# Experts of a sparse FFN: down products two chunks behind the gate-up products, three buffers

## The diff under test

TensorE's order becomes gate-up 0, 1, 2, down 0, gate-up 3, down 1, and so on to gate-up 7, then down 5 between the transposes, then down 6 and down 7. The split down weights (wdh, wdl) and the split activations (ath, atl) get a third buffer each, and the waits for free buffers follow. In tiles under 256 tokens VectorE splits the gate-up weights of chunk 2 ahead of the activation of chunk 0, and the down weights of chunk 0 behind it.

```diff
--- before.py
+++ after.py
@@ -2179,7 +2179,7 @@
 
 
 
-    RAW = 4
+    RAW, DOWN = 4, 3
     G3 = LARGE // P
     B6 = 2 * G3
     with ExitStack() as ctx:
@@ -2188,7 +2188,7 @@
         wg = [t_.sb(f"wg{r}", [P, KD, 2, P]) for r in range(RAW)]
         wd = [t_.sb(f"wd{r}", [P, D]) for r in range(RAW)]
         wgh, wgl = ([t_.sb(f"{n}{z}", [P, KD, 2, P], F32R) for z in range(2)] for n in ("wgh", "wgl"))
-        wdh, wdl = ([t_.sb(f"{n}{z}", [P, D], F32R) for z in range(2)] for n in ("wdh", "wdl"))
+        wdh, wdl = ([t_.sb(f"{n}{z}", [P, D], F32R) for z in range(DOWN)] for n in ("wdh", "wdl"))
         nxt, cur = (t_.sb(n, [P, G3, 2], I32) for n in ("nxt", "cur"))
         lim = t_.sb("lim", [P, 1], I32)
         pos, inside = (t_.sb(n, [P, G3]) for n in ("pos", "inside"))
@@ -2198,7 +2198,7 @@
         bin_, bgu = (t_.sb(n, [P, 2 * NF]) for n in ("bin", "bgu"))
         bd = t_.sb("bd", [P, D])
         t1, sg, t2, t4, at = ([t_.sb(f"{n}{z}", [P, LARGE]) for z in range(2)] for n in ("t1", "sg", "t2", "t4", "at"))
-        ath, atl = ([t_.sb(f"{n}{z}", [P, LARGE], F32R) for z in range(2)] for n in ("ath", "atl"))
+        ath, atl = ([t_.sb(f"{n}{z}", [P, LARGE], F32R) for z in range(DOWN)] for n in ("ath", "atl"))
         part = [[t_.sb(f"part{j}{z}", [P, HALF]) for z in range(2)] for j in range(2)]
         y = t_.sb("y", [P, G3, D])
         down = [t_.ps(f"d{n}") for n in range(B6)]
@@ -2398,7 +2398,7 @@
                         pe.wait_ge(act_ready, 2 * NF * i + 2 * f + 2)
                         if f == 0:
                             pe.wait_ge(y_ready, B6 * i + B6)
-                    z = f % 2
+                    z = f % DOWN
                     for h in range(2):
                         if stacked(g, size):
 
@@ -2419,20 +2419,21 @@
                     gate_up(i, 0, size)
                     for f in range(1, NF):
                         gate_up(i, f, size)
-                        if f < NF - 1:
+                        if 2 <= f < NF - 1:
                             for g in range(ng):
-                                down_product(i, f - 1, g, ng, size)
+                                down_product(i, f - 2, g, ng, size)
                     pe.wait_ge(g_in, 16 * G3 * i + 32 * G3)
                     for g in range(ng):
-                        down_product(i, NF - 2, g, ng, size)
+                        down_product(i, NF - 3, g, ng, size)
                         if g < 2:
                             read = NF * i + NF - (1 if four_banks(size) and g == 0 else 0)
                             pe.wait_ge(gate_read if two_halves(size) else sig, read)
                             pe.wait_ge(gu_read, read)
                         turn(i + 1, 2 * g, 2 * ng, size)
                         turn(i + 1, 2 * g + 1, 2 * ng, size)
-                    for g in range(ng):
-                        down_product(i, NF - 1, g, ng, size)
+                    for f in (NF - 2, NF - 1):
+                        for g in range(ng):
+                            down_product(i, f, g, ng, size)
 
                 pe.wait_ge(g_in, 16 * G3)
                 for b in range(B6):
@@ -2457,7 +2458,7 @@
                     if free is not None:
                         act.wait_ge(down_mm, free)
                     act.wait_ge(wd_in[f % RAW], 16 * (NF // RAW) * i + 16 * (f // RAW) + 16)
-                    act.activation(wdh[f % 2][:, :], wd[f % RAW][:, :], ACT.Copy).then_inc(wdh_ready, 1)
+                    act.activation(wdh[f % DOWN][:, :], wd[f % RAW][:, :], ACT.Copy).then_inc(wdh_ready, 1)
 
                 def save_x(i, nb, size=LARGE):
                     for b in range(nb):
@@ -2501,7 +2502,7 @@
                         di, nf = divmod(f + 2, NF)
                         split_gate_up(i + di, nf, 2 * NF * i + 2 * f + 2)
                         di, nf = divmod(f + 1, NF)
-                        split_down(i + di, nf, NF * i + f + 1)
+                        split_down(i + di, nf, NF * i + NF if f == NF - 1 else NF * i + max(1, f))
                         if f < before:
                             scale(i, f, before)
 
@@ -2558,7 +2559,7 @@
 
                     dve.wait_ge(b_ready, i + 1)
                     for f in range(NF):
-                        z = f % 2
+                        z, d = f % 2, f % DOWN
                         if two_halves(size):
                             add_halves(f, 0, t1[z][:, w], gate_read)
                             add_halves(f, 1, t2[z][:, w], gu_read)
@@ -2567,7 +2568,9 @@
                             dve.wait_ge(gu_mm, 2 * NF * i + 2 * f + 2)
                             tsc(t2[z][:, w], gu[1][:, w], bgu[:, NF + f:NF + f + 1], LIMIT + 1.0, ALU.add,
                                 ALU.min).then_inc(gu_read, 1)
-                        if f == 0:
+                        if f == 0 and four_banks(size):
+                            split_gate_up(NF * i + 2, 0, 2)
+                        elif f == 0:
                             split_down(NF * i, 0, 0)
                         dve.wait_ge(gu_read, NF * i + f + 1)
                         if two_halves(size):
@@ -2577,23 +2580,26 @@
                         dve.wait_ge(sig, NF * i + f + 1)
                         dve.wait_ge(prod, NF * i + f + 1)
                         chain(stt(at[z][:, w], sg[z][:, w], GATE_LIMIT, t4[z][:, w], ALU.min, ALU.mult))
-                        if f:
-                            dve.wait_ge(down_mm, NF * i + f)
-                        chain(dve.tensor_copy(ath[z][:, w], at[z][:, w]))
+                        if f >= DOWN:
+                            dve.wait_ge(down_mm, NF * i + f - 1)
+                        chain(dve.tensor_copy(ath[d][:, w], at[z][:, w]))
                         if stacked(nb // 2 - 1, size):
                             for a, b, t, c in ((0, tail, atl, 0), (tail, size, ath, P // 2)):
-                                tt(t[z][:, a + c:b + c], at[z][:, a:b], ath[z][:, a:b].bitcast(F32),
+                                tt(t[d][:, a + c:b + c], at[z][:, a:b], ath[d][:, a:b].bitcast(F32),
                                    ALU.subtract).then_inc(act_ready, 1)
                         else:
-                            tt(atl[z][:, w], at[z][:, w], ath[z][:, w].bitcast(F32), ALU.subtract).then_inc(act_ready, 2)
+                            tt(atl[d][:, w], at[z][:, w], ath[d][:, w].bitcast(F32), ALU.subtract).then_inc(act_ready, 2)
                         if f == NF - 1:
                             take_biases(i + 1)
                             save_x(i + 1, nb, size)
-                        split_gate_up(NF * i + f + 2, z, (f + 2) % RAW)
+                        if f == 0 and four_banks(size):
+                            split_down(NF * i, 0, 0)
+                        else:
+                            split_gate_up(NF * i + f + 2, z, (f + 2) % RAW)
                         if f == NF - 1:
                             add_bias(i, nb, size)
                         else:
-                            split_down(NF * i + f + 1, 1 - z, (f + 1) % RAW)
+                            split_down(NF * i + f + 1, (f + 1) % DOWN, (f + 1) % RAW)
 
                 def add_bias(i, nb, size):
                     dve.wait_ge(bd_in, 16 * i + 16)
```

## The program it belongs to

```python
def moe_ffn(h, w_router, b_router, w_gu, b_gu, w_down, b_down):
    # top-4-of-32 routing; xs = the rows of h sorted by expert
    ...
    gu = lax.ragged_dot(xs, w_gu, sizes) + b_gu[e_sorted]
    x_glu = jnp.minimum(gu[:, :D_FF], SWIGLU_LIMIT)
    x_lin = jnp.clip(gu[:, D_FF:], -SWIGLU_LIMIT, SWIGLU_LIMIT)
    act = x_glu * jax.nn.sigmoid(SWIGLU_ALPHA * x_glu) * (x_lin + 1.0)
    out = lax.ragged_dot(act, w_down, sizes) + b_down[e_sorted]
    out = out * gates.reshape(-1)[order][:, None].astype(out.dtype)
    y = jnp.zeros_like(t).at[tok].add(out)
```

## Baseline

| | before |
|---|---|
| median of 3 runs | 4856.6 us (4851.29 to 4858.19) |
| profiled execution, its time | 4848.43 us |
| profiled execution, its span | 4846.8 us |
| TensorE matmuls busy | 4687.4 us (97%) |
| TensorE weight loads busy | 4097.8 us (85%) |
| VectorE busy | 2774.3 us (57%) |
| ScalarE busy | 1913.8 us (39%) |
| 4500 to 4550 us (tiles of 160): TensorE, VectorE busy | 48.52, 42.82 us |

### Its profile

How to read it: one execution, slowest core, us unless ns; L and a number is a source line. 1 busy time by engine, 2 the same in 40 slices (tenths; PEclk the granted TensorE clock), 3 DMA queues, 4 the chain that set the end, 5 groups by cost and what they waited for, 6 DMA issues and landing times.

```text
span 4846.8 us, 75346 instructions
## 1 busy us (share of the span) xinstructions
PE 4687.4 (97%) x26296; PEld 4097.8 (85%) x26296; DVE 2774.3 (57%) x5766; ACT 1913.8 (39%) x3133; POOL 684.9 (14%) x711
## 2 busy tenths in 40 slices
PE   8999999999889999999799999999999999999997
PEld 7888888788679987787799999999988888898886
DVE  4343333111356677555555566666667777778886
ACT  4212112111136672233333333343445555555554
POOL 0000000232212001123001101111111111111111
PEclk9999999999999999999899999999999999999998
DMA  4322222322444445543445546556566666777776
GB/s 140 111 70 81 72 80 83 117 89 90 158 176 145 134 168 182 169 139 122 174 148 191 195 154 211 192 187 208 191 216 226 217 211 226 250 252 252 255 269 238
DMA packets 261986, 822.71 MB, mean 170 GB/s; under 512 B 39801, under 2 KB 70772, under 8 KB 224245
## 3 DMA queue, kind: packets, MB, share of 16 engines
q1 hardware_dynamic: 228632, 714.76, 41.0%
q0 software_dynamic: 28304, 87.76, 7.8%
q10 hardware_dynamic: 4829, 17.31, 1.0%
HBM read 661.14 MB, written 163.88 MB: 170 GB/s over the span
## 4 chain that ended last, share of the span: by engine, by line
PE 45%; DMA 3%; issue 1%; DVE 1%; ACT 1%; POOL 0%; POOLq 0%; DVEq 0%; ACTq 0%; SPq 0%
PE ex_d L2411 13%; PE ex_g L2388 10%; PE ex_g L2390 8%; PE ex_g L2384 6%; PE ex_d L2384 2%; PE ex_d L2406 2%; PE ex_g L2365 1%; PE ex_d L2390 1%; DMA out<-ex_y,ex_cur 1%; DMA ex_xg<-h_d,ex_nxt 1%; DMA ex_nxt<-slots_d 1%; ACT ex_wgh L2453 0%; PE ex_d L2365 0%; DVE ex_wdl L2533 0%; DVE ex_y L2608 0%
## 5 line engine op out<-in xcount | busy, mean ns | idle before, releaser
L2390 PE MATMUL ex_g<-ex_x,ex_wgl 128*128 128x256 f32 (+12 forms) x3456 | 982.8, 284 | 0.0
L2388 PE MATMUL ex_g<-ex_x,ex_wgh 128*128 128x288 f32 (+5 forms) x3584 | 759.4, 304 | 1.4 <-DVE ex_x L2545 1.4
L2390 PEld LDWEIGHTS ex_g<-ex_x,ex_wgl 128*128 128x128 f32 x3456 | 652.5, 189 | 4.3
L2527 DVE TENSOR_TENSOR ex_wgl<-ex_wg,ex_wgh 128x2048 fp32r<-128x2048 f32 x274 | 626.6, 2287 | 42.4 <-ACT ex_wgh L2453 42.2
L2453 ACT ACTIVATE ex_wgh<-ex_wg 128x2048 fp32r<-128x2048 f32 x274 | 523.5, 1911 | 303.6 <-PE ex_g L2390 276.3
L2388 PEld LDWEIGHTS ex_g<-ex_x,ex_wgh 128*128 128x128 f32 x3584 | 594.9, 188 | 11.2 <-DVE ex_x L2545 1.8
L2384 PE MATMUL ex_g<-ex_x,ex_wgh 128*128 128x512 f32 (+6 forms) x1664 | 526.8, 374 | 1.0 <-DVE ex_t L2557 1.0
L493 PE MATMUL prj_p<-prj_wh,prj_hh 128*128 128x512 f32 x1280 | 500.7, 391 | 1.4 <-DVE prj_hl L620 1.4
L493 PE MATMUL prj_p<-prj_wh,prj_hl 128*128 128x512 f32 x1280 | 499.1, 390 | 0.0
L493 PE MATMUL prj_p<-prj_wl,prj_hh 128*128 128x512 f32 x1280 | 498.9, 390 | 0.0
L2411 PE MATMUL ex_d<-ex_wdh,ex_ath 128*128 128x512 f32 x992 | 400.9, 404 | 24.5 <-DVE ex_ath L2585 12.9
(11 more groups left out here) (419 smaller groups left out, 8772.4 us busy)
## 6 DMA issues: line engine op xcount, KB each, us to landing
ex_wg<-in_w_gu SPq DMA_DIRECT2D x276, 1024.0 KB, 5.3
ex_wd<-in_w_down SPq DMA_DIRECT2D x276, 512.0 KB, 6.4
qkv_d<-prj_o SPq DMA_DIRECT2D x144, 256.0 KB, 2.0
wo_spare<-qkv_d SPq DMA_DIRECT2D x40, 768.0 KB, 4.3
prj_raw<-in_w_in SPq DMA_DIRECT2D x109, 256.0 KB, 3.4
ex_bd<-in_b_down SPq DMA_DIRECT2D x34, 512.0 KB, 8.6
gate_d<-prj_o SPq DMA_DIRECT2D x64, 256.0 KB, 2.0
mix_ring<-gate_d SPq DMA_DIRECT2D x32, 512.0 KB, 4.1
```

The costliest lines, as they stand in the source:

```text
L2388: pe.matmul(out[:, 0:size], h[:, k, j, :], x[:, k, 0:size], start=(k == 0 and x is xh), stop=False)
L2390: last = pe.matmul(out[:, 0:size], l[:, k, j, :], xh[:, k, 0:size], start=False, stop=(k == KD - 1))
L2527: tt(flat(wgl[z][:, :, :, :]), flat(wg[r][:, :, :, :]), flat(wgh[z][:, :, :, :]).bitcast(F32), ALU.subtract).then_inc(wgl_ready, 1)
```

## On the chip

The kernel now needs 0.65% more time.

| | before | changed |
|---|---|---|
| median | 4856.6 us (4851.29 to 4864.95, 6 runs) | 4888.6 us (4877.98 to 4900.74, 6 runs) |
| profiled execution, its time | 4848.43 us | 4879.48 us |
| profiled execution, its span | 4846.8 us | 4877.8 us |
| TensorE matmuls busy | 4687.4 us (97%) | 4699.4 us (96%) |
| VectorE busy | 2774.3 us | 2777.2 us |

Ratio 1.0065, 95% interval 1.005 to 1.008: the changed kernel is slower by 0.65%.

A forecast was written before the change was run, and what follows sets the result against it. TensorE was taken to set the pace in the experts, with almost nothing to gain. Terms of 12 + 15 + 10 less 9 us of overlap made 28 us more: 4885 us, range 4854 to 4915.

The forecast's parts named there:

- TensorE had little to gain: In the experts, TensorE sets the pace; it waits 12.9 us for activations, the most the change can remove, and 11.7 us for gathered rows.
- a few tenths each: Tiles over 256 columns were to lose a few tenths of a us each.
- Tiles of 256 tokens stand at gate-up 2 for their PSUM bank: 12 us: At gate-up 2, TensorE stands 2.1 us in 6 tiles until VectorE has read gate-up 1's bank: 12 us.
- Tiles under 256 tokens lose by VectorE's late splits: 15 us net: In 14 tiles, VectorE's split waits for ScalarE's copy and chunk 3's split is delayed: 1 to 1.5 us each, about 15 us net.
- 3.1 us at gate-up 2: In tiles under 256 columns, gate-up 2 can start at about 4490.8 us; TensorE had stood from 4487.7 to 4489.5 us already.
- The gathered rows cost 10 us more: At a tile's gathered rows, wanted about 2.3 us earlier, five waiting tiles lose about 2 us more each: 10 us.
- 9 us of overlap between the terms: Over the whole kernel, 9 us is taken off the sum of 12, 15 and 10 us as overlap.
- The opposite case: VectorE runs ahead, new stalls only replace time at the gather, all 12.9 us are saved: 4844 us; chance of faster 0.15.

## Looking back

### Why the prediction held, and where its steps missed

The prediction was 4885 us, 28 us more than before; the median is 4888.6 us, 32 us more. The main cause: at the start of a tile TensorE now goes from gate-up 1 straight to gate-up 2, and VectorE is not ready for it: gate-up products wait 38.7 us in the changed kernel's trace and 1.0 us in the one before. With only this part of the new order, and the end of the tile as before, the kernel took 4890.5 us, which is all of the loss (ratio 1.0069 against 1.0065 for the whole change). With the third buffers alone it took 4855.1 us beside 4853.2 us before. The prediction named these stalls and their causes. That its total came out so close is in part luck, as the steps show.

- **TensorE had little to gain.** Right. It waited 12.9 us in all for activations, and this wait vanished. It vanished as well with only the new end of a tile, the start being as before, so the lag at the start isn't what was needed for it. The 14 tiles of more than 256 tokens took 1229.3 us before and 1229.2 us after: nothing waited there that a longer lag could free. Their own price, "a few tenths each" in the prediction, was zero.
- **Tiles of 256 tokens stand at gate-up 2 for their PSUM bank: 12 us.** The mechanism was right, the size a little low. The wait is 2.03 us, and the gap between matmuls is 2.19 us over the usual one. The tiles took 430.7 instead of 414.0 us, 16.7 us more; two of the six cost another 1.5 us each through a lower clock. With a second pair of banks for the odd chunks the tiles took 414.5 us, and the kernel 4873.0 us, 16 us less than the changed one. The wait itself answers to a rule that the Trainium skill states in "PSUM — Partial Sum Buffer", section "PSUM bank collisions raise a hardware error": the chip does not hold back an engine that touches a bank in use by another, so software must. This case shows the price of that wait; no run here shows a collision.
- **Tiles under 256 tokens lose by VectorE's late splits: 15 us net.** The kind of stall was right, its place and size in part wrong. The prediction had 3.1 us at gate-up 2 (4487.7 to 4490.8 us; by its rows the stop begins at 4489.54 less 1.90, 4487.64 us) and left the one at gate-up 3 without a number. Measured were 0.91 us at gate-up 2 and 1.85 us at gate-up 3 in a tile of 160 tokens, 2.8 us together, against 1.90 us at the first down product before. The 3.1 us took the start of ScalarE's copy from the old trace, 7.30 us after the tile's start. With the new order at the start alone that still held, and gate-up 2 waited 3.19 us; in the changed kernel the new end of the tile before brings the copy to 5.02 us, which the prediction didn't count. For all 14 of these tiles with everything in it, the trace shows 15.8 us more (5.4 in the five of 240 to 208, 10.4 in the nine smaller ones). Part of this loss is made by the split that was brought forward. With VectorE's old order there a tile of 160 tokens waits 1.83 us at its start, and the kernel took 4878.1 us, a ratio of 1.0042 against 1.0065 with intervals that just overlap.
- **The gathered rows cost 10 us more.** This step missed in size. The waits for them were 6.2 us in four tiles after the change and 11.7 us in five before, but single traces vary: with the old end of a tile, three kernels waited 11.7 (before), 3.9 (new start only) and 7.1 us (third buffers only), mean 7.6; with the new end, five traces show 6.2 (the change), 14.0 (VectorE's old order), 13.0 and 10.5 (alternating banks at 256 tokens, two traces) and 16.2 us (new end only), mean 12.0. So the direction may be right, at some 4 us and not 10. The prediction held the length of a tile fixed and shortened the time up to the rows by one down product, 2.3 us. (The spacing of 0.23 us behind that figure isn't in the rows it named, which stand right behind a wait and show 0.34 us; elsewhere in the old trace it holds, as from 4473.09 to 4473.32 us.) But TensorE also reaches the rows of a 160-token tile later by the new stalls (0.91 + 1.85 us against 1.90 us), 0.9 us, and by 1.5 us more where the clock fell; this part is worked out, not isolated. In the kernel's time the cost doesn't show: with the new end alone it took 4863.8 us, a ratio of 1.0013 with an interval that includes no change, and putting the old end back into the changed kernel gained nothing, as the stalls at gate-up 2 then grew.
- **9 us of overlap between the terms.** No run shows this term by itself. They do show an overlap of another kind: the waits at the gate-up products were 45.0 us with the new start alone and 38.7 us with both halves. The opposite case that the prediction weighed, in which the new stalls only take the place of time at the gathered rows (4844 us), did not come: 38.7 us of new stalls stand against 5.5 us less at the rows.
- **A cost that no step named: the clock.** In the changed kernel's trace TensorE's granted clock falls to half (1.2 GHz) for a short stretch seven times in the tiles of 256 and fewer tokens, each time at the end of one of the waits or within 1.1 us of it; a tile of 256 tokens with such a stretch took 72.7 us and one without 71.2 us, so 1.5 us each, about 11 us in all. Before there was one there, twice as long, in the last tile. Thus the sum was close because terms that were too large and a cost that was left out nearly cancelled.

In the traces of one execution each the 20 tiles of 256 and fewer tokens took 32.5 us more. The waits listed account for 19 us of it (38.7 us of new ones at the gate-up products, less 12.9 and 1.0 of old ones, less 5.5 at the rows), the clock for about 8 to 9 us net, and the rest, 4 to 5 us, isn't isolated. Part of it is that the gap is longer than the listed wait (2.19 against 2.03 us): over the 17 waits that the changed kernel has more, that would be 2.7 us, an estimate. The profiled execution, 4879.5 us, lies near the lower end of the six times; what the others had more of isn't known, since they have no trace. The varying tiles of 192 to 160 tokens are where it must be sought.

### What to carry to other kernels

A longer lag between producer and consumer takes a filler out of one place in the loop, here the down product that covered VectorE's work between gate-up 1 and gate-up 2. Before software-pipelining deeper, list for the first iterations what each wait still has in front of it, and not only the wait that is to be relieved: here 13 us of waits were removed and 39 us made, while the steady state had no waits to lose. Try the parts of a reordering one by one: here the new end alone removed all waits for activations. Where a bank was the limit, a second bank was the cure: alternating banks took the tile of 256 tokens from 71.2 to 69.0 us. And work moved forward in a queue must have its input ready: before the early split VectorE stood 1.41 us for ScalarE's copy, and all that follows came later. At gate-up 1, VectorE's first read of the bank starts 12.7 us after a 160-token tile's start with it and 11.2 us without.

### What the runs showed of the hardware that was not expected

A wait of 2 us can cost 3.5 us, because the granted clock may halve after it. Two tiles of 256 tokens in the changed kernel, both after the same wait; first one with the lower clock, then one without:

```profile
3721.13 0.77 PE L2384 MATMUL ex_g<-ex_x,ex_wgh 128*128 128x512 f32 x1 [2.04 <-DVE ex_t L2558]
3721.69 0.42 PE L2390 MATMUL ex_g<-ex_x,ex_wgl 128*128 128x256 f32 x1
3721.90 0.63 PE L2384 MATMUL ex_g<-ex_x,ex_wgh 128*128 128x512 f32 x1
3722.33 0.41 PE L2390 MATMUL ex_g<-ex_x,ex_wgl 128*128 128x256 f32 x1
```

```profile
3793.84 0.47 PE L2384 MATMUL ex_g<-ex_x,ex_wgh 128*128 128x512 f32 x1 [2.03 <-DVE ex_t L2558]
3794.15 0.28 PE L2390 MATMUL ex_g<-ex_x,ex_wgl 128*128 128x256 f32 x1
3794.27 0.39 PE L2384 MATMUL ex_g<-ex_x,ex_wgh 128*128 128x512 f32 x1
3794.50 0.28 PE L2390 MATMUL ex_g<-ex_x,ex_wgl 128*128 128x256 f32 x1
```

Busy time of each engine, then the granted clock (0.50 and 1.00), the busy share of the DMA engines and their GB/s, in a stretch of either tile:

```profile
3722.00:3724.00 2.00, 2.00 (x8) 1.71 (x8) 1.72 (x6) 2.00 (x2) 0.00 (x0) 0.50 0.70 156
3794.00:3797.00 3.00, 3.00 (x18) 2.62 (x18) 2.12 (x6) 3.00 (x4) 0.00 (x0) 1.00 0.98 168
```

A pair of matmuls takes 0.64 us (3721.69 to 3722.33) at 1.2 GHz and 0.35 us at 2.4 GHz. The page "TensorE: Matmul & The Clock Gate" of the Trainium skill tells, in its section "HAM oscillation — how this bites in real kernels", of kernels whose waits bring the clock down so that the next work starts slowly; the rows of the first tile agree in this, with a wait of 2.04 us. But equal waits didn't do so each time: 2.04 us did, 2.03 us did not, and in the kernel before waits of 1.90 us, and one of 2.44 us, had no such stretch behind them. What tells these cases apart was not tried.
